# First layer of a two-layer block: who sums the squares, who makes the sliding means and the indicators, and where small VectorE work stands

**Profile.** The page is one execution under the profiler, slowest core; times in us unless marked ns, Lnnn a source line. Parts: engine busy times, 40 slices in busy tenths (PEclk is TensorE's granted clock), DMA queues, the critical chain, the costliest instruction groups (busy, mean ns, idle before and its releaser), DMA issues.

```text
span 1631.6 us, 21648 instructions
## 1 busy us (share of the span) xinstructions
PE 1581.8 (97%) x7790; PEld 1229.9 (75%) x7790; DVE 1024.8 (63%) x1539; ACT 734.8 (45%) x1142; POOL 196.9 (12%) x140
## 2 busy tenths in 40 slices
PE   5999999999999999999999999999999999999997
PEld 3673677787688888888878677768768888888886
DVE  6698876543447746745767997654344773674574
ACT  6774767432444423423453266743244441442342
POOL 2050014220030000000021402422002000000002
PEclk7997999999999999999999999999999999999998
DMA  5232332132022323232243133212202323232322
GB/s 185 98 117 65 110 117 89 49 103 91 13 91 93 101 91 103 90 104 90 90 139 115 65 102 112 98 52 91 90 14 90 104 90 103 91 103 90 98 83 90
DMA packets 45437, 151.29 MB, mean 93 GB/s; under 512 B 5040, under 2 KB 5296, under 8 KB 44720
## 3 DMA queue, kind: packets, MB, share of 16 engines
q1 hardware_dynamic: 45360, 150.24, 27.8%
HBM read 142.88 MB, written 7.34 MB: 92 GB/s over the span
## 4 chain that ended last, share of the span: by engine, by line
PE 91%; DVE 4%; ACT 3%; issue 1%; DMA 1%; SPq 0%; DVEq 0%; ACTq 0%
PE psum L1344 25%; PE psum L1346 25%; PE psum L1347 25%; PE psum L1377 4%; PE psum L1524 2%; PE psum L1535 2%; PE psum L1502 2%; PE psum L1510 2%; PE psum L1412 2%; PE psum L1386 1%; PE psum L1398 1%; ACT wh L534 1%; DVE wl L888 1%; PE psum L1657 1%; ACT ering L806 0%
## 5 line engine op out<-in xcount | busy, mean ns | idle before, releaser
L534 ACT ACTIVATE wh<-raw 128x1024 fp32r<-128x1024 f32 x226 | 239.4, 1059 | 584.1 <-PE psum L1347 571.7
L1344 PE MATMUL psum<-a_hi,wh 128*128 128x512 f32 x1072 | 425.2, 397 | 10.2 <-DVE a_lo L953 10.1
L1346 PE MATMUL psum<-a_lo,wh 128*128 128x512 f32 x1072 | 420.6, 392 | 0.0
L1347 PE MATMUL psum<-a_hi,wl 128*128 128x512 f32 x1072 | 420.4, 392 | 0.0
L888 DVE TENSOR_TENSOR wl<-raw,wh 128x1024 fp32r<-128x1024 f32 x222 | 273.5, 1232 | 130.4 <-ACT wh L534 130.1
L1344 PEld LDWEIGHTS psum<-a_hi,wh 128*128 128x128 f32 x1072 | 203.4, 190 | 64.5 <-DVE a_lo L953 11.8
L1344 PE MATMUL psum<-b_hi,wh 128*128 128x512 f32 x608 | 240.4, 395 | 8.2 <-DVE x_sb L1222 4.4
L1347 PE MATMUL psum<-b_hi,wl 128*128 128x512 f32 x608 | 236.8, 389 | 0.0
L1346 PE MATMUL psum<-b_lo,wh 128*128 128x512 f32 x608 | 236.8, 389 | 0.0
L1347 PEld LDWEIGHTS psum<-a_hi,wl 128*128 128x128 f32 x1072 | 203.2, 190 | 43.3
L1346 PEld LDWEIGHTS psum<-a_lo,wh 128*128 128x128 f32 x1072 | 203.5, 190 | 41.1
(11 more groups left out here) (207 smaller groups left out, 2011.8 us busy)
## 6 DMA issues: line engine op xcount, KB each, us to landing
raw<-in_w_main SPq DMA_DIRECT2D x106, 512.0 KB, 3.3
raw<-in_w_up SPq DMA_DIRECT2D x88, 512.0 KB, 3.2
raw<-in_w_down SPq DMA_DIRECT2D x32, 512.0 KB, 3.2
raw<-in_w_last SPq DMA_DIRECT2D x16, 384.0 KB, 3.0
bias_scratch<-ptr SPq DMA_DIRECT2D x16, 256.0 KB, 3.4
bias<-bias_scratch SPq DMA_DIRECT2D x16, 256.0 KB, 3.9
sw<-in_small SPq DMA_DIRECT2D x2, 1152.0 KB, 6.4
raw<-in_w_first SPq DMA_DIRECT2D x4, 512.0 KB, 4.9
```

Source lines behind the costliest of these rows:

```text
L534: act.activation(wh[:, slot(b)].rearrange("p k m -> p (k m)")[:, 0:width], raw[:, slot(b), 0:width], ACT.Copy).then_inc(w_hi, 1)
L1344: pe.matmul(out_ap, wh[:, slot(b), k, :], his[:, k, :], start=((begin or first) and i == 0), stop=False)
L1346: pe.matmul(out_ap, wh[:, slot(b), k, :], los[:, k, :], start=False, stop=False)
L1347: last = pe.matmul(out_ap, wl[:, slot(b), k, :], his[:, k, :], start=False, stop=(end and i == len(tiles) - 1))
```

**Timings so far.**

| what | value |
|---|---|
| median of 3 runs | 1634.03 us (1628.46 to 1635.84) |
| profiled execution, its own time | 1633.34 us |
| its span in the trace | 1631.6 us, granted clock 0.982 of full |
| busy: PE, PEld | 1581.8 us (97%), 1229.9 us (75%) |
| busy: DVE, ACT, POOL | 1024.8 us (63%), 734.8 us (45%), 196.9 us (12%) |
| chain that ended last | PE 91%, DVE 4%, ACT 3%, issue 1%, DMA 1% |
| L930, a tap of the convolution, DVE x120 | 98.7 us, 822 ns each |
| L508, a sum of squares, POOL x48 | 78.8 us, 1642 ns each |

**Reference program.**

```python
D_MODEL, SEQ, DEPTH, GROUP_WIDTH, CONV_KERNEL, MEM_LEN, D_FF = 1024, 512, 2, 256, 31, 256, 2816
for l in range(DEPTH):
    h = rmsnorm(x, norm_mix[l])                       # mean of squares over 1024 features
    proj = h @ w_in[l]                                # 15 chunks of 128 columns
    ua, cq, ckv, kr, qc, kc, vc, ud = jnp.split(proj, IN_SPLITS, axis=-1)
    ya = conformer_conv(ua, ...)                      # gate, 31 causal taps, layernorm, silu, product
    yb = mla(cq, ckv, kr, ..., cos, sin, positions)   # angles = positions * inv_freq
    yc = diff_attention(qc, kc, vc, positions, rel_bias, ...)   # bias rel_bias[t5_bucket(rel)]
    yd = multiscale_pool(ud, pool_w[l], pool_scale[l])  # sliding means over 2, 4, 8, 16 minus ud
    x = x + jnp.concatenate([ya, yb, yc, yd], axis=-1) @ w_out[l]
    x = x + memory_cross_attention(rmsnorm(x, norm_xa[l]), mem, mem_norm[l], ...)   # rmsnorm of mem
    x = x + conv_glu_ffn(rmsnorm(x, norm_ffn[l]), ...)
return rmsnorm(x, norm_final)
```

**Modification.** Most of it lies in the first layer. The squares of x are summed by TensorE: behind the three matmuls of each tile of the first chunk comes one float32 matmul of the identity with the squares, into a PSUM bank that ScalarE then copies out, and the second bias tile moves into the first chunk. VectorE makes the sliding means, in both layers, and GpSimd no longer does. Of the eight indicator tiles VectorE makes six for the first three bias tiles, three for the next seven and two for the last six. The angles are reduced beside chunks 4 to 7 instead of between the first splits, the memory is scaled behind the last query product instead of beside chunks 6 and 7, its root and the sine are taken at chunk 8, and the taps are handed out in other counts, in the second layer too.

```diff
-        DVE_INDS = ((0,), (1, 3))
-        ACT_INDS = ((2, 4, 6), (5, 7))
+        DVE_INDS = [((0, 2, 4), (1, 3, 5))] * 3 + [((0,), (1, 3))] * 7 + [((0,), (1,))] * 6
+        ACT_INDS = [tuple(tuple(g for g in range(odd, 8, 2) if g not in dve[odd]) for odd in range(2))
+                    for dve in DVE_INDS]
+
+        def made(groups, s, odd):
+
+            return sum(len(r) for tile in groups[:s] for r in tile) + sum(len(r) for r in groups[s][:odd + 1])
...
-                    if first and n == 12:
+                    if first and n == 16:
                         sp.wait_ge(mem_scaled, KT)
                         sp.dma_start(mem_norm, memf[:]).then_inc(mem_out, 16)
...
-                def window_sums(i):
-
-                    pool.wait_ge(g_dve, 8 + i)
-                    u = ud[:, i, :]
-
-                    step(pool.tensor_tensor(psa[:, 0:526], u[:, 1:527], u[:, 0:526], ALU.add))
-                    if i == 0:
-                        step(pool.tensor_tensor(psb[64:P, 0:524], psa[64:P, 2:526], psa[64:P, 0:524], ALU.add))
-                    else:
-                        step(pool.tensor_tensor(psb[:, 0:524], psa[:, 2:526], psa[:, 0:524], ALU.add))
-                        step(pool.tensor_tensor(psa[:, 0:520], psb[:, 4:524], psb[:, 0:520], ALU.add))
-                        step(pool.tensor_tensor(psb[64:P, 0:512], psa[64:P, 8:520], psa[64:P, 0:512], ALU.add))
-
-                def window_differences(i):
-
-                    u = ud[:, i, :]
-                    if i == 0:
-                        wins = ((slice(0, 64), psa, 14), (slice(64, P), psb, 12))
-                    else:
-                        wins = ((slice(0, 64), psa, 8), (slice(64, P), psb, 0))
-                    for rows, win, o in wins:
-                        inv16 = cst[rows, CCOLS["inv16"] + 16 * i:CCOLS["inv16"] + 16 * i + 16]
-                        invw = cst[rows, CCOLS["invw"] + i:CCOLS["invw"] + i + 1]
-                        pool.tensor_tensor(win[rows, o:o + 16], win[rows, o:o + 16], inv16, ALU.mult)
-                        step(pool.tensor_scalar(win[rows, o + 16:o + S], win[rows, o + 16:o + S], invw, None,
-                                                ALU.mult))
-                        pool.tensor_tensor(u[rows, PPAD:PPAD + S], win[rows, o:o + S], u[rows, PPAD:PPAD + S],
-                                           ALU.subtract).then_inc(ud_done, 1)
-                    pool.wait_ge(ud_done, 2 * i + 2)
...
-                if first:
-                    sum_squares(0)
-                for i in range(2):
-                    window_sums(i)
-                    window_differences(i)
...
                 if first:
                     act.wait_ge(edges, 1)
                     indicators(0)
+                    hi(0)
                     act.wait_ge(rel_full, 1)
                     act.activation(bias0[:], TR[1][:, 0:1], ACT.Copy, scale=1.0 / C_DIFF).then_inc(bias0_in, 1)
                     act.wait_ge(bias0_in, 1)
-                    hi(0)
-                    indicators(1)
-                    evict_bias(0)
                     for i in range(KT):
                         act.wait_ge(in_x[i // 2], 16)
                         split_x(i, 0, c("g0", i))
+                        if i == 1:
+                            indicators(1)
+                        if i == 3:
+                            evict_bias(0)
+                    hi(1)
                     evict_bias(1)
-                    hi(1)
+                    act.wait_ge(ss_in, KT)
+                    act.activation(ssum[:], V[1], ACT.Copy).then_inc(first_ss, 1)
                     indicators(2)
-                if first:
                     hi(2)
                 roots("stat_mix", c("eps6"), 1.0 / D)
                 row_of("stat_mix")
...
-                        if n == 5:
-                            act.wait_ge(mem_sums, 1)
-                            act.activation(mroot[:], TR[0][:, 0:M], ACT.Sqrt, bias=c("eps6"),
-                                           scale=1.0 / D).then_inc(mem_root, 1)
-                        if n == 6:
-                            act.wait_ge(angles, 1)
-                            act.activation(rope[64:P, :], turns_all[64:P, :], ACT.Sin).then_inc(rope_in, 1)
                     if n == 7:
                         latent_squares()
                     if n == 8:
                         roots("stat_q", c("eps6"), 1.0 / QR)
                         roots("stat_kv", c("eps6"), 1.0 / P)
+                        if first:
+                            act.wait_ge(mem_sums, 1)
+                            act.activation(mroot[:], TR[0][:, 0:M], ACT.Sqrt, bias=c("eps6"),
+                                           scale=1.0 / D).then_inc(mem_root, 1)
+                            act.wait_ge(angles, 1)
+                            act.activation(rope[64:P, :], turns_all[64:P, :], ACT.Sin).then_inc(rope_in, 1)
...
+                def pool_window(i):
+
+                    u = ud[:, i, :]
+                    dve.wait_ge(g_dve, 8 + i)
+                    step(dve.tensor_tensor(psa[:, 0:526], u[:, 1:527], u[:, 0:526], ALU.add))
+                    if i == 0:
+                        step(dve.tensor_tensor(psb[64:P, 0:524], psa[64:P, 2:526], psa[64:P, 0:524], ALU.add))
+                        wins = ((slice(0, 64), psa, 14), (slice(64, P), psb, 12))
+                    else:
+                        step(dve.tensor_tensor(psb[:, 0:524], psa[:, 2:526], psa[:, 0:524], ALU.add))
+                        step(dve.tensor_tensor(psa[:, 0:520], psb[:, 4:524], psb[:, 0:520], ALU.add))
+                        step(dve.tensor_tensor(psb[64:P, 0:512], psa[64:P, 8:520], psa[64:P, 0:512], ALU.add))
+                        wins = ((slice(0, 64), psa, 8), (slice(64, P), psb, 0))
+                    for rows, win, o in wins:
+                        inv16 = cst[rows, CCOLS["inv16"] + 16 * i:CCOLS["inv16"] + 16 * i + 16]
+                        invw = cst[rows, CCOLS["invw"] + i:CCOLS["invw"] + i + 1]
+                        step(dve.tensor_tensor(win[rows, o:o + 16], win[rows, o:o + 16], inv16, ALU.mult))
+                        dve.tensor_tensor(u[rows, PPAD:PPAD + 16], win[rows, o:o + 16], u[rows, PPAD:PPAD + 16],
+                                          ALU.subtract)
+                        dve.scalar_tensor_tensor(u[rows, PPAD + 16:PPAD + S], win[rows, o + 16:o + S], invw,
+                                                 u[rows, PPAD + 16:PPAD + S], ALU.mult, ALU.subtract).then_inc(ud_done, 1)
+                    dve.wait_ge(ud_done, 2 * i + 2)
...
                     lo(0)
+                    for i in range(2):
+                        split_x(i, 0, c("g0", i))
                     indicators(1)
-                    for i in range(KT):
+                    for i in range(2, KT):
                         split_x(i, 0, c("g0", i))
-                        if i < 4:
-                            reduce_angles(i)
                     lo(1)
                     indicators(2)
                 for n in range(12):
@@ -1041,12 +1034,15 @@
                     if first and n > 0:
                         indicators(n + 2)
                     lo(n + 2)
-                    if first and n == 6:
+                    if first and 4 <= n < 8:
+                        reduce_angles(n - 4)
+                    if first and n == 10:
                         dve.wait_ge(mem_root, 1)
                         step(dve.reciprocal(mroot[:], mroot[:]))
-                    if first and 6 <= n < 8:
-                        for k in range(4 * n - 24, 4 * n - 20):
-                            dve.tensor_tensor(memf[:, k, :], memf[:, k, :], mroot[:], ALU.mult).then_inc(mem_scaled, 1)
+                    if n == 9:
+                        latents()
+                    if n in (9, 10):
+                        pool_window(n - 9)
...
-                    if n == 9:
-                        latents()
-                    if n >= 2:
-                        convolve({2: 2, 3: 2, 8: 7, 9: 2, 10: 3, 11: 3}.get(n, 4))
+                    if n >= 2 and first:
+                        convolve({2: 3, 3: 3, 4: 3, 5: 8, 6: 4, 7: 4, 8: 4, 9: 2, 10: 3, 11: 0}[n])
+                    elif n >= 2:
+                        convolve({2: 3, 3: 3, 4: 5, 5: 5, 6: 5, 7: 5, 8: 8, 9: 1, 10: 1, 11: 1}[n])
 
                 for h in range(4):
                     dve.tensor_tensor(qm(h), v_wait(f"uq{h}"), rope[:], ALU.mult).then_inc(v_dve, 1)
-                    convolve(2 if h < 3 else 16)
+                    convolve((1 if h < 3 else 0) if first else (2 if h < 3 else 12))
...
+                    for k in range(KT):
+                        dve.tensor_tensor(memf[:, k, :], memf[:, k, :], mroot[:], ALU.mult).then_inc(mem_scaled, 1)
                     for i in range(4):
                         mask_tile(i)
+                    convolve(4)
...
-                        convolve(len(taps))
+                        convolve(len(taps) - 9 if first else len(taps))
```

(60 more changed lines are left out.)

**Forecast.** It took TensorE to bound the kernel almost throughout; minus 7, plus 0.7, plus 2 to 4 us, and perhaps a little gained where VectorE ran slow beside GpSimd, were summed to about minus 6 us: 1628 us, between 1618 and 1637.

**Outcome.** Slower: a run takes 0.6% more time than it did.

| | before | after |
|---|---|---|
| median (8 runs each) | 1634.6 us (1628.46 to 1635.84) | 1643.98 us (1639.27 to 1645.92) |
| ratio, 95% interval | | 1.006 [1.0046, 1.0073] |
| span of the profiled execution | 1631.6 us | 1643.0 us |
| DVE: busy, instructions | 1024.8 us, x1539 | 1019.8 us, x1578 |
| POOL: busy | 196.9 us | 139.4 us |

What follows compares the result with a forecast made beforehand.

Steps and rivals of the forecast that it cites:

- The first product about 7 us faster: First product: with the angles and GpSimd's sums taken out, the third bias tile starts about 7 us earlier, 5 if the clock dips.
- About 0.7 us more before the query products: Before the query products: one more indicator on ScalarE costs about 0.7 us.
- The taps at the attention's start cost 2 to 4 us: Attention's start: nine taps ahead of a weight split, three behind; partly hidden by a weight-load wait, costing 2 to 4 us.
- The sliding means leave GpSimd, which was not on the chain: Sliding means: they leave GpSimd, which was not on the chain of waits; no cost was given for them.
- The way to end slower: First product at low clock, sums costing 13.8 us, taps delaying attention 5 us: about 1644 us; slower by over 0.5% 0.11.

**Why the prediction was wrong.**

It forecast 1628 us (1618 to 1637); the kernel took 1643.98 us. The main cause of the slower time is work that the change put on VectorE ahead of weight splits and query products that TensorE waits for: 18 convolution taps instead of 2 at the first layer's attention, and the sliding means of the second layer. With 16 of the taps put back behind the last query product the kernel took 1633.23 us, with the second layer's means put back on GpSimd 1636.01 us, and with both 1628.86 us, against 1632.07 us for the kernel before on the same chip.

- **The first product about 7 us faster: right.** The third bias tile starts 7.9 us earlier (35.07 against 42.95), at the full clock. The prediction named two causes, the angle steps between the splits and GpSimd's sums of squares, and did not tell them apart. With the angle steps put back between the splits, and the sums left on TensorE, the tile still starts at 35.32 us. So the angle steps were not the cause, and GpSimd is the likely one, though no run put its sums back alone: beside it a split took 1.64 us instead of 0.75, and an angle step of two inputs 1.65 instead of 0.69. The Trainium skill's "GPSIMD Engine Reference", section "1. Specifications", says that GpSimd shares its SBUF interfaces with VectorE and that they contend when VectorE's instruction has two SBUF inputs or runs in a two-port mode; the trace agrees for these two operations, which both have two SBUF inputs.
- **About 0.7 us more before the query products: right.** TensorE's wait for ScalarE at the first of them grew from 2.21 to 2.92 us, and of the 7.9 us 7.5 are left at the last bias tile.
- **The taps at the attention's start cost 2 to 4 us: the step that failed in the first layer.** From the last bias tile to the layernorm's mean product the first layer takes 48.1 us instead of 37.1. The prediction set the nine taps of the first step against TensorE's wait for a weight load and called part of them hidden. That wait was 0.8 us (the load took 6.34 us, but TensorE had other products meanwhile), and it stood ahead of the next step's weight split. The split behind the nine taps had no room: in the kernel before it ended at 186.28 us and TensorE used it from 186.34. The change puts nine taps there instead of two; seven more at 0.79 us from start to start are 5.5 us, and TensorE now waits 5.6 us for that split. The prediction also counted three taps behind it, where the program has three in each of the next three steps. For all 16 taps added, 12.6 us, VectorE had one long gap of 2.9 us, which leaves 9.7; TensorE comes back at half its clock twice (granted 0.50 from 185 to 187 us and from 209.3 to 211.3), where matmuls of 256 columns follow each other at 0.21 us instead of 0.12, about 1.3 and 1.5 us more. That sum is an estimate from the rows. The runs give 9.5 to 12.2 us for the 16 taps (46.6 to 48.1 us in four profiles that have them there, 35.9 and 37.1 in two that do not). With only seven of the first step's taps put back the stretch took 40.7 us, so the nine behind the first step, treated as nearly free, cost 3.6 to 4.8 us.
- **The sliding means leave GpSimd, which was not on the chain: the step that was missing.** It counted what the means leave, not where they arrive. In the second layer VectorE had no room: before, its taps and query products already stood on the chain there, and it was busy 9.69 of 10 us from 925 to 935 us. The means add 8.6 us to its program (3.6 and 5.0) right ahead of the query products, and GpSimd no longer slowing the taps gives back less. TensorE waits 2.6 us for VectorE, against 1.0 before, and falls to half its clock (granted 0.50 from 929 to 941 us): eight query products take 8.08 us behind the wait, and eight of the same shape ahead of it 4.30. So from the latent sums to the layernorm's mean product it takes 93.0 us instead of 86.1. With the means on GpSimd it takes 86.1 us at the full clock; with the second layer's taps undone instead it stays at 94.2 us.
- **The way to end slower: its time was right by chance.** It named 1644 us by a low clock in the first product, 13.8 us for the sums, and 5 us of taps. The first product ran at the full clock; the taps cost about twice that, and the rest came from the second layer. Its own prices do not reach 1644 either: sums dearer by 6.9 us, taps of 5, minus 7 and plus 0.7 make about 1640.
- **The sum of the prediction does not add up.** Minus 7, plus 0.7 and plus 2 to 4 make minus 2.3 to minus 4.3 us, not minus 6. The rest would have to come from taps that run faster once GpSimd is quiet, which had no price. The 120 taps did get shorter, 750 ns instead of 822, which is 8.6 us of VectorE's time; how much of it reached TensorE no run shows.

In the two profiles the first product gives -7.9 us, the way to the last bias tile +0.4, the first layer's attention up to the mean product +11.1 and the second layer's stretch +6.9: together +10.5 us of the 11.4 us between the two spans.

**What to carry to other kernels.**

Before work is handed to an in-order engine, sum what that engine has to do between one thing that the critical engine waits for and the next, and compare it with its own idle time there. A transfer on the chain is not a wait of the critical engine: how long that engine stood still is read from its own timeline, here 0.8 us beside a load of 6.34 us. Work taken off an idle engine is free only if the receiving engine is idle at that place, in every layer that runs the code. Here a wait of TensorE was also paid behind its end, at the lower clock: 8.08 us instead of 4.30 for eight products of one shape.

**What the hardware showed that I had not expected.**

The stretch around the latent sums of the first layer, 24 matmuls of one column between two bias tiles, has the same TensorE program in the changed kernel and in all six variants, and yet it took three lengths from one profiled execution to another: 15.9 us in the changed kernel (91.39 to 107.27) and in two variants, 14.3 in the two with the second layer's means back on GpSimd, and 12.7 in two (91.61 to 104.31 in the one with seven of the first layer's taps back). The granted clock goes with it, first in the changed kernel, then in the one with seven taps back:

```profile
97.00:103.00 6.00, 6.00 (x18) 4.89 (x19) 4.95 (x9) 4.34 (x7) 0.00 (x0) 0.57 0.47 134
```
```profile
97.00:103.00 6.00, 6.00 (x30) 5.02 (x30) 5.54 (x10) 4.95 (x9) 0.00 (x0) 1.00 0.39 127
```

So single spans of these kernels can differ by 3 us over a stretch in which TensorE runs the same program; the account above rests on stretches between two marks, and on medians. What decides the length is open: there is one profile of each kernel, VectorE's and GpSimd's programs differ between them, and the two at 12.7 us ran on another chip than the other four variants.
